# A gated-delta-rule layer in 128-token chunks, its scan and its preparation placed between the levels of the chunk inverse

## The diff under test

- **Chunks.** A chunk is a whole tile of 128 tokens: one scan step per tile and half where there were two. The inverse gets a seventh level, of block size 64, computed on 64x64 blocks of all heads at once (`top_level`, `top_delta`) without a mask.
- **Inverse.** T is no longer updated by products but transposed anew from U at each level (`level_T`), one PSUM bank `TB` for both halves, copied by ACT. POOL makes the first T. `M` has one buffer instead of two.
- **Norms.** q and k are left unnormed. The reciprocal norms go into the scalars with which DVE, ACT multiply anyway (`b_b2`, `b_vbf`, `b_be`, `b_rq2`, and the scale of the output). The 16 rounds L1442, L1794 go.
- **Gates.** The 16 gate columns become the stationary operand, with 256, 256 and 32 tokens moving, after tiles 2 and 3; the turn back after tile 4, the sums after tile 10. ACT's steps stand in its list at tiles 3, 4, 6, 8, 12, 14 and 20, DVE's at tiles 5, 7, 9, 13 and 22.
- **Order.** PE's list for tile `i` holds, between the levels of its inverse, the scan of tile `i-1`, the products of old states, preparation of tile `i+1` (decay `G`, `kk`) and the output transposes of `i-1`. These side products take turns in three banks `FB`; each waits until the product three earlier has been read (`bank_free`, `emptied`). ACT's and DVE's lists follow the same order.
- **Output.** Outputs are computed with tokens on partitions. Squares and their sums are one ACT step per head, root, reciprocal and scale are per-token scalars, and the outputs are transposed back and gated tile by tile. POOL's products L1381 go, as do L1410 for outputs, L1589 and L1907. The sample's share comes last.
- **Sample.** The states of two heads are loaded ahead into `b_st`; the other six after the last attention product and the first two heads' columns. The correction of the values no longer goes through PE (`b_ub`, `b_ot`).
- **Memory.** The working tiles start in slots 2 and 3 of `w_hi` and `w_lo`. Three constant loads stand where one did, ahead of the conv state; two loads after the projection go.

The core of the diff (removed lines left out; `...` where lines are left out):

```diff
+            at("b_pad0", [P, 2 * KMAX * P])
+            at("b_e1", [P, 2, 2, 4, P])
+            at("b_pad1", [P, 2 * KMAX * P + 2 * KMAX * P - 16 * P])
+            at("b_kbe", [P, 2, 4, P])
+            at("b_vb", [P, 2, 4, P])
+            at("b_e2", [P, 2, 2, 4, P])
+            at("b_kd", [P, 2, 2, 4, P])
+            for name in ("T", "U", "Z", "M", "vn"):
+                at(f"b_{name}", [P, 2, 4, P])
...
+        TB = acc[:, 0, 0, :]
+        FB = [acc[:, 0, 1, :], acc[:, 1, 0, :], acc[:, 1, 1, :]]
...
+        def bank_jobs():
+            for hb in range(2):
+                yield "G", 0, hb
+            for hb in range(2):
+                yield "kk", 0, hb
+            for i in range(QT + 1):
+                if i >= 2:
+                    yield from (("wS", i - 1, 0), ("qS", i - 1, 0), ("wS", i - 1, 1), ("qS", i - 1, 1))
+                if i >= 1:
+                    yield from (("S", i - 1, 0), ("in", i - 1, 0), ("S", i - 1, 1), ("in", i - 1, 1))
+                yield from (("kT", i, 0), ("vT", i, 0), ("kT", i, 1), ("vT", i, 1))
+                if i < QT:
+                    yield "G", i + 1, 0
+                yield "kq", i, 0
+                if i < QT:
+                    yield "G", i + 1, 1
+                if i >= 1:
+                    yield "oT", i - 1, 0
+                if i < QT:
+                    yield from (("kk", i + 1, 0), ("kk", i + 1, 1))
+                yield "kq", i, 1
+                if i >= 1:
+                    yield "oT", i - 1, 1
+
+        JOBS = list(bank_jobs())
...
+        def emptied(job):
+            kind, i, hb = job
+            u = unit(i, hb)
+            return {"G": (b_e, 2 * u + 2), "kk": (b_a, u + 1), "kT": (b_kvd, 2 * u + 1), "vT": (b_kvd, 2 * u + 2), "kq": (b_att, u + 1),
+                    "wS": (b_vnc, u - 1), "qS": (b_oq, u - 1), "S": (b_s, u + 1), "in": (b_oc, u + 1), "oT": (b_of, u + 1)}[kind]
...
+                sp.dma_start(b_cm[:, :, :], aps["c_btile"]).then_inc(b_landed, 16)
+                sp.dma_start(b_cs[:, :, :], aps["c_bsample"]).then_inc(b_landed, 16)
+                sp.dma_start(b_lvl[:, :, :], aps["c_lvl"]).then_inc(b_landed, 16)
...
+                def lowest(i):
+                    w = width(i)
+                    for hb in range(2):
+                        pool.wait_ge(b_a, unit(i, hb) + 1)
+                        if i >= 1:
+                            pool.wait_ge(b_zp, lev(i - 1, LEVELS - 1, hb) + 1)
+                        mask(i, 0, hb)
+                    for hb in range(2):
+                        if i >= 1:
+                            pool.wait_ge(b_delta, 11 * i)
+                        pool.wait_ge(b_m, masked(i, 0, hb) + 1)
+                        nc.gpsimd.tensor_tensor(b_T[0:w, hb, :, 0:w], ident[0:w, 0:w].unsqueeze(1).to_broadcast([w, 4, w]),
+                                                b_M[0:w, hb, :, 0:w], ALU.subtract).then_inc(b_m, 1)
...
+                def gate_products(pieces):
+
+                    for cs in pieces:
+                        out = misc[1][0:2 * HB_, cs.start % SEQ:cs.start % SEQ + cs.stop - cs.start]
+                        for k in range(KD):
+                            for q, (w, a) in enumerate(((b_wab_hi, act_hi), (b_wab_hi, act_lo), (b_wab_lo, act_hi))):
+                                last = nc.tensor.matmul(out, w[:, k, :], a[:, k, cs], start=(k == 0 and q == 0), stop=(k == KD - 1 and q == 2))
+                    last.then_inc(b_gate_pe, 1)
...
+                    if j == 2:
+                        pe.wait_ge(b_wabr, 1)
+                        pe.wait_ge(r_ready, norm_no[m] + 1)
+                        gate_products((slice(0, 256), slice(256, SEQ)))
+                    if j == 3:
+                        pe.wait_ge(b_gate_act, 1)
+                        gate_products((slice(SEQ, TOK),))
+                    if j == 4:
+                        gate_turn()
+                    if j == 10:
+                        gate_sums()
...
+                def bank_free(kind, i, hb):
+
+                    at = JOBS.index((kind, i, hb))
+                    if at >= 3:
+                        pe.wait_ge(*emptied(JOBS[at - 3]))
...
+                def top_level(i):
+
+                    H = HALF_T
+                    pe.wait_ge(b_tu, lev(i, LEVELS - 1, 1) + 1)
+                    pe.wait_ge(b_tc, 8 * (i + 1))
+                    for hb in range(2):
+                        for h in range(4):
+                            c = (4 * hb + h) * H
+                            nc.tensor.matmul(ZB[0][0:H, c:c + H], b_e1[H:P, i % 2, hb, h, 0:H], b_U[H:P, hb, h, H:P], start=True, stop=True)
+                    for hb in range(2):
+                        for h in range(4):
+                            c = (4 * hb + h) * H
+                            last = nc.tensor.transpose(TB[0:H, c:c + H], b_U[0:H, hb, h, 0:H], ident[0:H, 0:H])
+                    last.then_inc(b_zp, 1)
...
+                        turn_lowest(i, hb)
+                    level_Z(i, 1, 0)
+                    level_Z(i, 1, 1)
+                    if i >= 2:
+                        job_wS(i - 1, 0)
+                        job_qS(i - 1, 0)
+                    level_D(i, 1, 0)
+                    level_D(i, 1, 1)
+                    if i >= 2:
+                        job_wS(i - 1, 1)
+                        job_qS(i - 1, 1)
+                    for k in range(2, LEVELS):
+                        level_Z(i, k, 0)
+                        level_T(i, k, 0)
+                        level_Z(i, k, 1)
+                        if k == 2 and i >= 1:
+                            job_S(i - 1, 0)
+                            job_in(i - 1, 0)
+                        if k == 3:
+                            job_kT(i, 0)
+                        if k == 4:
+                            job_G(i + 1, 0)
+                        if k == 5:
+                            job_kk(i + 1, 0)
+                        level_T(i, k, 1)
...
+                        if k == 4:
+                            job_G(i + 1, 1)
+                            if i >= 1:
+                                job_oT(i - 1, 0)
+                        if k == 5:
+                            job_kq(i, 1)
+                            if i >= 1:
+                                job_oT(i - 1, 1)
+                    top_level(i)
+                    top_delta(i)
 ...
+                def scaled(i, hb):
+                    w = width(i)
+                    act.wait_ge(b_ndve, 2 * i + 2)
+                    for h in range(4):
+                        hh = 4 * hb + h
+                        last = nc.scalar.activation(b_o[0:w, hb, h, :], b_o[0:w, hb, h, :], ACT.Copy, scale=b_f[0:w, i, hh:hh + 1])
+                    last.then_inc(b_on, 1)
...
+                        if k == 3 and i >= 1:
+                            squares(i - 1)
+                        if k == 4:
+                            if i >= 1:
+                                deviation(i - 1)
+                            exps(i + 1, 0)
+                            if i >= 1:
+                                scaled(i - 1, 0)
+                                scaled(i - 1, 1)
+                            exps(i + 1, 1)
+                    copy_top(i)
...
+                        if k == 4:
+                            exponents(i + 1, 0)
+                            if i >= 1:
+                                out_scale(i - 1)
+                            attention(i, 0)
+                            exponents(i + 1, 1)
+                            if i >= 1:
+                                gated(i - 1, 0)
```

More of the change, by code:

```diff
@@ L1425, in pe @@
                         sums(b_sq, 128, misc[0], j - 2).then_inc(b_sum, 1)
-                pe.wait_ge(b_wabr, 1)
-                for i in range(QT + 1):
-                    for k in range(KD):
-                        for q, (a, w) in enumerate(((act_hi, b_wab_hi), (act_lo, b_wab_hi), (act_hi, b_wab_lo))):
-                            last = nc.tensor.matmul(misc[1][0:width(i), i * 2 * HB_:(i + 1) * 2 * HB_], a[:, k, tcols(i)], w[:, k, :],
-                                                    start=(k == 0 and q == 0), stop=(k == KD - 1 and q == 2))
@@ new lines, in job_wS @@
+                def job_wS(i, hb):
+                    bank_free("wS", i, hb)
+                    pe.wait_ge(b_wc, unit(i, hb) + 1)
+                    pe.wait_ge(b_s, unit(i - 1, hb) + 1)
+                    for h in range(4):
+                        last = nc.tensor.matmul(job_bank("wS", i, hb)[:, h * P:(h + 1) * P], b_qkv[:, HB_ + 4 * hb + h, tcols(i)],
+                                                b_S[:, 4 * hb + h, :], start=True, stop=True)
+                    last.then_inc(b_scan, 1)
@@ new lines, in job_qS, with new_values @@
+                def job_qS(i, hb):
+                    bank_free("qS", i, hb)
+                    for h in range(4):
+                        last = nc.tensor.matmul(job_bank("qS", i, hb)[:, h * P:(h + 1) * P], b_qkv[:, 4 * hb + h, tcols(i)],
```

(39 more changed lines are left out.)

1024 lines of the change are left out of this document (618 added, 406 removed).

## The computation

```python
A = jnp.where(stri, jnp.einsum('bhncd,bhnsd->bhncs', kb, k) * dec, 0.0)      # kb = k * beta
Tm = lax.linalg.triangular_solve(eye + A, eye, left_side=True, lower=True)
u = Tm @ (v * beta);  w = Tm @ (kb * exp(G));  attn = (q @ k.T) * dec
v_new = u - w @ S                      # S: 128x128 state of a head
o = (q * exp(G)) @ S + attn @ v_new
S = S * exp(Gl) + (k * exp(Gl - G)).T @ v_new
o = rmsnorm(o, norm_w) * silu(z);  y = o @ w_out
```

## Where the time went without the edit

| | |
|---|---|
| median of 3 runs | 3428.65 us (3428.21 to 3429.25) |
| profiled execution, first to last instruction | 3424.1 us (the page has no other time for it) |
| PE busy | 3185.5 us, 93% |
| DVE, ACT, POOL busy | 44%, 27%, 20% |
| mean granted clock of PE | 0.912 of 2.4 GHz |
| chain that ended last | PE 88%, DVE 6%, ACT 2%, DMA 1% |

### Its profile

How to read it: one execution, slowest core, us unless ns; L and a number is a source line. 1 busy time by engine, 2 the same in 40 slices (tenths; PEclk the granted TensorE clock), 3 DMA queues, 4 the chain that set the end, 5 groups by cost and what they waited for, 6 DMA issues and landing times.

```text
span 3424.1 us, 55496 instructions
## 1 busy us (share of the span) xinstructions
PE 3185.5 (93%) x23266; PEld 3026.9 (88%) x23266; DVE 1492.3 (44%) x2092; ACT 924.3 (27%) x1639; POOL 670.1 (20%) x558
## 2 busy tenths in 40 slices
PE   7999889999999888898999993999999999899998
PEld 6888579999999888887999993999998895799997
DVE  4344234333576444434533347434354442343333
ACT  3344322222333111112222221222233443232221
POOL 2000222222310022211411142222220001232213
PEclk9788899999999788887999995999997888999999
DMA  3123523333323000022343330433331235333342
GB/s 98 37 70 108 181 74 113 122 124 121 104 74 88 14 1 1 1 60 70 98 130 122 122 113 25 134 124 122 122 108 37 70 110 147 106 103 126 119 127 87
DMA packets 431660, 317.87 MB, mean 93 GB/s; under 512 B 17181, under 2 KB 417998, under 8 KB 429143
## 3 DMA queue, kind: packets, MB, share of 16 engines
q1 hardware_dynamic: 421751, 277.52, 26.6%
q0 software_dynamic: 9728, 37.75, 3.5%
HBM read 299.94 MB, written 71.68 MB: 109 GB/s over the span
## 4 chain that ended last, share of the span: by engine, by line
PE 88%; DVE 6%; ACT 2%; DMA 1%; issue 1%; POOL 1%; SPq 0%; POOLq 0%; ACTq 0%; DVEq 0%
PE acc L204 65%; PE acc L887 2%; PE acc L819 2%; PE misc L850 1%; PE misc L874 1%; PE misc L1504 1%; PE misc L833 1%; PE misc L1410 1%; PE acc L924 1%; PE acc L1508 1%; PE acc L1537 1%; PE acc L1536 1%; PE acc L1442 1%; PE misc L1496 1%; PE acc L1539 1%
## 5 line engine op out<-in xcount | busy, mean ns | idle before, releaser
L204 PE MATMUL acc<-act_hi,w_hi 128*128 128x272 f32 x3840 | 808.3, 292 | 19.7 <-DVE act_lo L248 8.3
L204 PE MATMUL acc<-act_lo,w_hi 128*128 128x272 f32 x3840 | 801.0, 290 | 0.0
L204 PE MATMUL acc<-act_hi,w_lo 128*128 128x272 f32 x3840 | 800.2, 290 | 0.0
L189 DVE TENSOR_TENSOR w_lo<-w_raw,w_hi 128x1024 fp32r<-128x1024 f32 (+1 forms) x366 | 586.4, 1602 | 315.8 <-ACT w_hi L182 314.4
L204 PEld LDWEIGHTS acc<-act_hi,w_hi 128*128 128x128 f32 x3840 | 608.8, 191 | 23.9 <-issue 9.7
L204 PEld LDWEIGHTS acc<-act_lo,w_hi 128*128 128x128 f32 x3840 | 609.0, 190 | 0.0
L204 PEld LDWEIGHTS acc<-act_hi,w_lo 128*128 128x128 f32 x3840 | 607.9, 190 | 0.0
L182 ACT ACTIVATE w_hi<-w_raw 128x1024 fp32r<-128x1024 f32 (+1 forms) x366 | 387.0, 1057 | 738.2 <-PE acc L204 670.0
L204 PE MATMUL acc<-h_hi,w_hi 128*128 128x272 f32 x2048 | 425.0, 289 | 0.0
L204 PE MATMUL acc<-h_lo,w_hi 128*128 128x272 f32 x2048 | 422.3, 287 | 0.0
L204 PE MATMUL acc<-h_hi,w_lo 128*128 128x272 f32 x2048 | 421.9, 287 | 0.0
(11 more groups left out here) (332 smaller groups left out, 3284.8 us busy)
## 6 DMA issues: line engine op xcount, KB each, us to landing
w_raw<-mlp_w SPq DMA_DIRECT2D x256, 512.0 KB, 4.0
new_a_kv_s<-cache_a_kv SPq DMA_DIRECT2D x128, 381.0 KB, 4.4
s_kv<-cache_a_kv POOLq DMA_DIRECT2D x40, 768.0 KB, 5.7
w_raw<-a_w_in SPq DMA_DIRECT2D x54, 512.0 KB, 4.1
w_raw<-b_w_in SPq DMA_DIRECT2D x32, 512.0 KB, 4.1
w_raw<-a_w_out SPq DMA_DIRECT2D x16, 576.0 KB, 4.7
s_kv<-cache_a_kv POOLq DMA_DIRECT2D x32, 192.0 KB, 3.9
new_a_kv_s<-cache_a_kv SPq DMA_DIRECT2D x16, 372.0 KB, 4.3
```

The costliest lines, as they stand in the source:

```text
L189: nc.vector.tensor_tensor(w_lo[:, t.slot, 0:t.kt, :], w_raw[:, t.raw, 0:t.kt, :], w_hi[:, t.slot, 0:t.kt, :].bitcast(F32), ALU.subtract).t ...
L204: last = nc.tensor.matmul(acc[:, t.first % 2, s, 0:HALF], w[:, t.slot, k, :], a[:, k, s * HALF:(s + 1) * HALF], start=(k == 0 and i == 0), ...
```

## Measured

Faster: a run takes 5.0% less time than it did.

The changed kernel took 3255.57 us in the median (3252.52 to 3261.73, four runs), the kernel before 3428.43 us beside it (3427.21 to 3429.25, four runs): a ratio of 0.9498, 95% interval 0.9485 to 0.9512.

The account below looks back on a forecast made before the run. PE bounds the kernel; only the delta-rule layer's serial 484.6 us can move. Terms 1 + 230 + 27 + 47 + 10.3, plus 12 before, make 327.3: 157.3 less, so 3271 us; own range 3240 to 3305, stretched 3225 to 3335.

Parts of the forecast that it names:

- Setup: Before the projection: two more loads ahead of the conv state, mostly running side by side, +2 us (bounds 0 and 6.2).
- Gates in the projection: Gate products, turns and sums between projection tiles, all on PE's path: +10 us, range 9 to 12.
- Norms: Between projection and first tile: gate products, norm broadcasts and gate sums, 51.9 us, go; about 1 us of evacuation remains.
- Tiles: Four prompt tiles of the delta-rule layer: 200 us at full clock plus 30 for lower clock, 230 in all.
- the walk: Step-by-step timing of the engines' lists: third tile 51.1 us at full clock, with a PE stop of 3.9 in level 4.
- Sample chunk: Last tile's scan and output plus sample preparation: 23.5 us at full clock, taken as 27 (22 to 35).
- Heads: Eight sample heads: DVE 4.3 and PE 4.1 us each, with slow stretches no shorter than before; 47 us (36 to 52).
- Norm: Output norm, only the sample's share left before the output projection: 10.3 us (8 to 16) in place of 36.9.
- The ring of banks: In the tiles: side products wait for their three banks to be emptied, 121 us a tile, 3525 us; chance 0.03.
- The lower clock for half the work: In the tiles: half of PE's work at double price, 22 us a tile instead of 7.5, +58, 3329 us; chance 0.16.
- hold the projection by hand-offs: In the projection: six gate hand-offs each hold PE 6 us, 36 together, 3307 us; chance 0.06.
- no stop falls on the path: In the delta-rule layer: PE dense at full clock, tiles 48 us or less, 3212 us in all; chance 0.12.

Follow-up runs that it names:

- run 2: Changed kernel with output transposes moved into the top level's two gaps, ACT's exponentials and scalings behind level 5's copies, DVE's masks and gates later: 3228.28 us.
- run 3: Changed kernel plus four 128-column products that nobody reads in each of the two gaps of every top level: 3249.62 us.
- Run 8: Kernel of run 7 with the sample chunk's w and u products ahead of the last tile's output transposes: 3208.90 us.
- run 9: The sample-reordered kernel with half of the heads' masked copy of the new values moved from DVE to ACT: 3213.45 us.
- run 1: Changed kernel with the output's scale and scalings ahead of the next tile's decay exponents and exponentials on DVE and ACT: 3255.07 us.
- run 4: Changed kernel with each group of four transposes of the inverse's levels 2 to 5 done twice: 3273.13 us.
- run 7: Kernel of run 2 plus unread filler products in both gaps of the first tile's top level: 3216.43 us.
- run 6: Changed kernel with the gate steps moved from between the projection's tiles to behind the last one: 3269.94 us.

## Review

### Why the prediction was right, point by point

- **Setup.** Predicted +2, measured +0.9: from the last evacuation before the layer to the conv state's transposes, 10.2 us (905.10 to 915.29) for 9.3 (905.69 to 914.95). The load took 6.18 us on the chain as before, so the loads ran side by side; what was added is the issuing of two more by SP, 0.47 each.
- **Gates in the projection.** Predicted +10 (9 to 12), measured 13.7: from the end of those transposes to the projection's end, 223.5 us for 209.9. The products cost what was worked out (5.59 for 6.0). Not foreseen was the clock behind the short passes of the sums: there 48 projection products took 8.98 us, 3 us more than their 6.00, at a granted clock of 0.67.
- **Norms.** The 51.9 us went, and 0.8 us of evacuation stands there, as predicted.
- **Tiles.** Predicted 230, 200 at full clock and 30 for the clock. Measured 213.2, from 1142.38 to the end of the last top level's product at 1355.55. The third tile took 54.95 us; at the granted 0.54 for 3.7 us and 0.72 for 6.0 it loses 1.7 and 1.7 to the clock, so 51.5 remain, where the walk gave 51.1. The walk held, its stop to 0.02 us; the term for the clock was too large, 7.5 for 3.4 in this tile. What it did not see is the first tile's stop of 3.23 us and the gaps of the top level as a cause of lower clock (runs 2 and 3).
- **Sample chunk.** Predicted 27, measured 32.8: the walk's 23.5 assumed full clock, and the w and u products ran at 0.50 behind the stop of 3.61 us. Run 8 has 23.8.
- **Heads.** Predicted 47, measured 37.2. PE's 4.1 us a head was right (4.13, run 9); the some 13 us added for slow stretches came mainly as 1.3 in the first state products (5.13 for 32 passes, where 16 take 1.89) and 1.8 in the last head (3.69 for 1.91). After the tiles' clock this is the most mis-sized term.
- **Norm.** Predicted 10.3, measured 8.7.
- **Rivals.** The ring of banks held PE in run 1, at the one bank that the walk had named. The lower clock for half the work did not come: the clock of the levels is 1.00, and stays so with the transposes doubled (run 4). The gates did not hold the projection by hand-offs, but by the clock behind them. That no stop falls on the path was wrong; run 2, without the stop and most of the lower clock around it, is 27 us shorter.
- **Outside the layer.** +11.7 us in the third MLP, which no part of the prediction held, and which hung on the length of PE's program (run 7). The terms of the layer came to 20.6 us less than their sum (177.9 for 157.3); this took more than half of it back, in the profiled execution.
- **Luck.** That the total came within 16 us is in part luck. Tiles and heads were 17 and 10 us too dear, the sample chunk and the gates 6 and 4 too cheap, and the third MLP's 11.7 were not in the sum. Without that stall the median would lie near 3244, at the lower end of the forecast's own range (3240 to 3305). The 4.5 us that the forecast kept for what surrounds the span are 2.1 in the profiled execution (3261.73 for 3259.6).

### What to carry to other kernels

Walk the lists of all engines through one steady period with the durations of the trace, and look for the engine that holds two orders' work in one step: that found the stop to a tenth of a microsecond. Where the walk shows a stop, move the waiting step into a gap that exists anyway; in run 2 it also kept the clock, in run 7 not behind every tile. And after a change of code length, compare the loops that were not touched, for a stop with no releaser on the page.

### What the runs showed of the hardware that was not expected

- A gap of 1.16 and one of 0.87 us, with small passes between, were followed by 3.7 us at a granted clock of 0.54 to 0.61 behind all four top levels of the changed kernel, though not behind the third of run 4; with filler in the gaps the clock stayed at full speed and the filler was free (run 3).
- A back-jump whose target lies three products ahead of the end of a piece of program cost 3.9 us of standing and 1.7 of clock, twice in an MLP: 11.2 of the 11.7 us.
- Twenty passes of eight columns, two of 64, a transpose and ten passes of one column (999.24 to 1002.88) left the projection at 0.67 of the full clock over 10.3 us (1001.7 to 1012.0); behind a transpose and ten passes of one column alone, a tile earlier, it had 1.00. Which of the passes do it was not tested; with them moved out of the projection, its clock was 0.99 for 0.98 (run 6).
